# Convolution feed-forward's first pair by itself and its weight splits four tiles ahead; mLSTM's seventh tile, odd layer's softmax weights and output rows in another order

## Chip, cores and metric

The kernel runs as one program on 1 core of one Trainium2 chip. The metric is device time in microseconds (us), the median of 3 runs. One execution of the kernel before was also taken by the hardware profiler; all rows below are of that execution.

## What is computed

A hybrid network of two blocks, 272 tokens (16 meta tokens and 256 of the input) by 1024 features in the first block and 256 tokens in the second, all in fp32:

```
# block 1, two layers: mixer, then convolution feed-forward, each with RMS norms around it
hs = hs + rms_norm(mix, w1);  mix = gated_deltanet(rms_norm(hs)) or mlstm(rms_norm(hs))
def conv_ffn(h, w_up, conv_w, conv_b, w_down):            # FFN_DIM 2816
    u = causal_depthwise_conv(h @ w_up, conv_w) + conv_b  # 3 taps
    gate, up = u[..., :FFN_DIM], u[..., FFN_DIM:]
    return (jax.nn.silu(gate) * up) @ w_down
# block 2, two layers: even (short convolution and windowed attention), odd (GLA and MLA), then SwiGLU
y = concatenate([gla_mixer(...), mla_mixer(...)]) @ od_w_out
x = layer_norm(ALPHA * x + y, g, b)
x = layer_norm(ALPHA * x + swiglu(x, w_gate, w_up, w_down), g, b)
```

## The kernel before

Everything is transposed: features on the 128 partitions, tokens along the free axis. All weights come as one stream of blocks of 128 x 1024 fp32 (512 KB). SyncE loads block n into one of four slots of `raw` once block n - 4 has been split. ScalarE writes the rounded high part (`split_hi`, L376, `whi`), VectorE the rest (`split_lo`, L381, `wlo`), also in four slots; `split_hi` of block n waits until TensorE has used block n - 4. Each product is three matmuls (`three`, L403 to L405): high by high, high by low, low by high. So one block is a tile of 8 x 3 = 24 matmuls.

Phases are of two kinds. In a "tiles" phase (`pe_tiles`: `up0`, `up1`, `ml_in`, `od_in` and others) each block makes one output tile in one of the eight PSUM banks. Its first three tiles are made together in a "wave", operand by operand, as the norm before it delivers operands; `fours_in_wave` puts the norm's sum of squares into that wave, from sums of four operands that VectorE forms (`pair_sum`). In a "wide" phase (`pe_wide`: `down0`, `down1`, `od_out` and others) each block adds to all eight banks, m = 0 to 7. A bank is taken when the counter `bank_free` says that its last reader is done.

The convolution feed-forward's up phases (`up0`, `up1`: 44 blocks, a gate tile and an up tile make a pair, 22 pairs) run on four engines. TensorE makes tile t. VectorE scales tiles t and t+1 by the norm's factor in place (L806, below "the products"); ScalarE makes the first tap and bias of each (L720, `conv_first`); VectorE adds two more taps to each (L728, four instructions, the last of which frees both banks); ScalarE does SiLU (L779); GpSimd multiplies gate by up and splits the result into `hf` (L833, L837, L839). Between these stand the splits of later blocks. `pairs` writes the 22 pairs as a loop of 5 turns with 4 pairs and then 2 pairs in a row. A result's place in `cv` is 2j or 2j + 1 in its turn. The order on VectorE in pair t is

```
            scaled(0)
            scaled(1)
            if f < 2:
                conv_rest(dve, st, a_, f"f{f}_{base}_{j}", tiles, i, 3, FFN_FIRST[f])
            ...
            split_lo(dve, b0 + t + FFN_TAIL, ii)
            split_lo(dve, b0 + t + 1 + FFN_TAIL, ii)
```

with FFN_TAIL = 5 and, on ScalarE, first taps, split t+5, SiLU, split t+6. The blocks before these, tiles 3 and 4, are split in `next_dve` and `next_act` ("fourth", "fifth"). `down0` takes eight banks in the order m = 0 to 7; those of m = 6 and 7 are the ones of tiles 42 and 43.

In the mLSTM layer's `ml_in`, ScalarE computes two rows of gates on 4 partitions in a chain of small activations (`ml_gates_act`, L1756 to L1771) with two table loads; the split of the seventh block (number 6, `split(2)`) stands behind that chain. VectorE (`ml_gates_dve`) splits block 6 before it goes on with the gates' prefix sums (`scan`), between which the products and splits of tiles 3 to 11 stand.

In the odd layer (`odd_pe`, `odd_act`, `odd_dve`, `odd_pool`) MLA's softmax and GLA's decayed scores run beside the tiles of `od_in`. GLA's keys come in six parts (VectorE L2573/L2576 or L2585, ScalarE exponentials, GpSimd product, TensorE scores); `mla_masked` and `mla_weights` are the softmax of two query blocks; TensorE transposes the weights (L2936). `od_out` starts with rows 0 to 2 for a first group of banks, then for a second, then for a third (`FIRST_ROWS`); before a bank's first use `od_banks_read` waits for its last reader in the odd layer: m = 0, 1 for the copies of tiles 15 and 16, m = 2, 3 for GLA's last products on VectorE, m = 4 to 7 for the logarithms on ScalarE (L2768).

Of the kernel before, what the change touches and what calls it, by code (L numbers as in the profile page):

```python
# [285 lines left out]
def build(nc, stream, params, consts, mla, hs_in, out, table):  # L286
# [454 lines left out]
    def pairs(engine, pair, steps_=None):  # L741

        with ExitStack() as loop:
            i = loop.enter_context(engine.Fori(0, 5))
            if steps_:
                loop.enter_context(steps_.repeat(5))
            for j in range(4):
                pair(j, i, 0)
# [15 lines left out]

    def ffn_act(act, f, g0):
        st, v, b0, c0 = S("ffn", "act"), S("ffn", "dve"), FIRST_BLOCK[f"up{f}"], CONV0[f"up{f}"]

# [2450 lines left out]
```

## Time and profile before

| | us |
|---|---|
| three runs, median (lowest to highest) | 1550.36 (1548.39 to 1550.62) |
| the profiled execution, its own time | 1549.72 |
| its span, first to last instruction | 1547.9 |
| TensorE busy | 1475.3 (95%) |
| VectorE busy | 1048.4 (68%) |
| ScalarE busy | 795.9 (51%) |
| GpSimd busy | 280.5 (18%) |
| mean granted clock of TensorE, share of full speed | 0.973 |

TensorE is busy nearly all the time, so what counts is where it stands still and where its clock is at the lower of its two levels. In the chain of work that ended last TensorE holds 66% of the span, VectorE 15%, ScalarE 9%.

### The profile page before, as it was taken

To read this page: it belongs to the slowest core of one execution; us is meant where nothing else is said; L and a number is where in the kernel's file an instruction comes from. 1 tells how busy PE (TensorE), PEld (TensorE's weight loads), DVE (VectorE), ACT (ScalarE), POOL (GpSimd) and SP (SyncE) were. 2 spreads that over 40 slices of the span, in tenths; PEclk is the share of its full clock that TensorE was granted. 3 is DMA by queue.
4 is the path that set the end of the run, shared out by engine and by line. 5 is a ranking of instruction groups with operands and counts; after the bars stand their busy time and mean duration, and the time that the engine had idled before them with its cause. 6 is when DMAs were issued, how large, how long until landed. Compare 5 with 4: busy or idle time off the path is not lost.

```text
span 1547.9 us, 32593 instructions
## 1 busy us (share of the span) xinstructions
PE 1475.3 (95%) x11745; PEld 1417.8 (92%) x11745; DVE 1048.4 (68%) x1751; ACT 795.9 (51%) x1393; POOL 280.5 (18%) x307
## 2 busy tenths in 40 slices
PE   6999969999999898999999899999999998999997
PEld 5997868789999898989999899899999988999997
DVE  4884783656888547756888647868665687686654
ACT  5554532445555447446555436545444477555443
POOL 0201200200455200000355300003330011033300
PEclk9998985999999999999999999999999999999999
DMA  5552230033555553433456554346555453365561
GB/s 202 177 178 84 91 97 1 1 123 109 175 169 181 168 175 95 153 96 123 147 179 178 175 183 145 110 139 203 187 182 187 136 166 109 109 202 186 182 187 59
DMA packets 61142, 222.56 MB, mean 144 GB/s; under 512 B 6784, under 2 KB 7808, under 8 KB 60672
## 3 DMA queue, kind: packets, MB, share of 16 engines
q1 hardware_dynamic: 60912, 220.17, 44.8%
q8 instruction: 61, 1.00, 0.3%
q10 hardware_dynamic: 144, 1.18, 0.2%
q14 instruction: 25, 0.20, 0.0%
HBM read 220.28 MB, written 1.05 MB: 143 GB/s over the span
## 4 chain that ended last, share of the span: by engine, by line
PE 66%; DVE 15%; ACT 9%; issue 7%; DMA 1%; DVEq 1%; ACTq 1%; SPq 0%
PE bank L403 17%; PE bank L404 17%; PE bank L405 17%; ACT whi L376 4%; DVE wlo L381 3%; DVE cv L728 2%; DVE bank L806 2%; ACT cv L720 2%; PE bank L422 1%; PE bank L429 1%; PE bank L423 1%; PE bank L1908 1%; PE bank L587 1%; ACT sq L607 1%; PE bank L1250 1%
## 5 line engine op out<-in xcount | busy, mean ns | idle before, releaser
L381 DVE TENSOR_TENSOR wlo<-raw,whi 128x1024 fp32r<-128x1024 f32 x412 | 519.5, 1265 | 305.3 <-ACT whi L376 304.8
L403 PE MATMUL bank<-xs,whi 128*128 128x258 f32 (+2 forms) x2080 | 601.0, 289 | 6.1 <-DVE wlo L381 5.8
L404 PE MATMUL bank<-xs,whi 128*128 128x258 f32 (+2 forms) x2080 | 593.6, 285 | 0.0
L405 PE MATMUL bank<-xs,wlo 128*128 128x258 f32 (+2 forms) x2080 | 591.2, 284 | 0.0
L376 ACT ACTIVATE whi<-raw 128x1024 fp32r<-128x1024 f32 x412 | 432.7, 1056 | 291.0 <-PE bank L405 282.8
L403 PEld LDWEIGHTS bank<-xs,whi 128*128 128x128 f32 x2080 | 393.8, 189 | 12.1 <-issue 6.0
L405 PEld LDWEIGHTS bank<-xs,wlo 128*128 128x128 f32 x2080 | 394.6, 190 | 0.0
L404 PEld LDWEIGHTS bank<-xs,whi 128*128 128x128 f32 x2080 | 394.2, 190 | 0.4 <-issue 0.2
L403 PE MATMUL bank<-hf,whi 128*128 (+3 forms) x1024 | 294.0, 287 | 10.8 <-DVE cv L728 9.0
L404 PE MATMUL bank<-hf,whi 128*128 (+3 forms) x1024 | 292.6, 286 | 0.0
L405 PE MATMUL bank<-hf,wlo 128*128 (+3 forms) x1024 | 292.5, 286 | 0.0
L403 PEld LDWEIGHTS bank<-hf,whi 128*128 128x128 f32 x1024 | 195.6, 191 | 11.9 <-DVE cv L728 9.4
L404 PEld LDWEIGHTS bank<-hf,whi 128*128 128x128 f32 x1024 | 196.1, 192 | 0.0
L405 PEld LDWEIGHTS bank<-hf,wlo 128*128 128x128 f32 x1024 | 195.8, 191 | 0.0
L728 DVE SCALAR_TENSOR_TENSOR cv<-bank,par,cv 128x271 f32<-128x271 f32 (+4 forms) x272 | 117.7, 488 | 34.8 <-ACT cv L720 34.7
L837 POOL CAST hf<-cv 128x256 f32 (+3 forms) x88 | 67.6, 768 | 383.8 <-DVE cv L814 376.4
L720 ACT ACTIVATE cv<-bank,par 128x272 f32<-128x272 f32 (+1 forms) x120 | 59.6, 546 | 100.8 <-DVE bank L806 84.8
L839 POOL TENSOR_TENSOR hf<-cv,hf 128x256 f32 (+3 forms) x88 | 99.9, 1136 | 16.6 <-POOL hf L837 15.6
L833 POOL TENSOR_TENSOR cv<-cv 128x272 f32<-128x272 f32 (+1 forms) x44 | 53.2, 1209 | 234.8 <-ACT cv L779 234.8
L806 DVE TENSOR_TENSOR bank<-bank,rs 128x256 f32<-128x256 f32 (+2 forms) x176 | 69.8, 426 | 5.6 <-PE bank L405 5.3
L422 PE MATMUL bank<-xs,whi 128*128 128x258 f32 (+2 forms) x192 | 52.1, 300 | 6.1 <-ACT xs L686 5.0
L785 ACT ACTIVATE head_v<-bank 128x1 f32<-128x1 f32 x88 | 14.9, 170 | 79.0 <-DVE bank L806 79.0
(464 smaller groups left out, 1484.7 us busy)
## 6 DMA issues: line engine op xcount, KB each, us to landing
raw<-stream SPq DMA_DIRECT2D x412, 512.0 KB, 3.7
con<-consts SPq DMA_DIRECT2D x1, 1284.5 KB, 7.6
big<-mla ACTq DMA_DIRECT2D x1, 1152.0 KB, 8.0
hs_sb<-hs SPq DMA_DIRECT2D x1, 1088.0 KB, 4.9
y_out<-hs_sb SPq DMA_DIRECT2D x8, 128.0 KB, 2.0
par<-params SPq DMA_DIRECT2D x1, 644.0 KB, 8.7
```

The source lines that it names most:

```text
L376: nc.scalar.activation(whi[:, s, :], raw[:, s, :], ACT.Copy).then_inc(hi_split, 1)
L381: nc.vector.tensor_tensor(wlo[:, s, :], raw[:, s, :], whi[:, s, :].bitcast(F32), ALU.subtract).then_inc(block_split, 1)
L403: nc.tensor.matmul(out_, whi[:, slot, w], hi, start=start, stop=False)
L404: nc.tensor.matmul(out_, whi[:, slot, w], lo, start=False, stop=False)
L405: return nc.tensor.matmul(out_, wlo[:, slot, w], hi, start=False, stop=stop)
L422: mm(o, whi[:, s, w], xs[:, k, T], start=(k == 0), stop=False)
L720: nc.scalar.activation(cv[:, slot, lo:T1], bk[:, lo:T1], ACT.Identity, **args).then_inc(*steps_.mark(f"{tag}{a}"))
L728: ins = nc.vector.scalar_tensor_tensor(o[:, lo + tap:T1], bk[:, lo:T1 - tap], w[:, taps - 1 - tap:taps - tap], o[:, lo + tap:T1], ALU.mult ...
L806: nc.vector.tensor_tensor(u, u, rs[:, 0, FFN_FIRST[f]:T], ALU.mult).then_inc(*st.mark(f"u{f}_{base}_{j}{a}"))
L833: nc.gpsimd.tensor_tensor(h, cv[:, 2 * j, t], h, ALU.mult).then_inc(*st.mark(f"h{f}_{base}_{j}"))
L837: nc.gpsimd.tensor_copy(hi, h).then_inc(*st.mark(f"hi{f}_{base}_{j}"))
L839: nc.gpsimd.tensor_tensor(lo, h, hi.bitcast(F32), ALU.subtract).then_inc(conv_taken, 2)
```

## The change

Five edits. **(1)** In `up0` and `up1` the first pair is written ahead of the loop, which then runs over tiles 2 to 41, and one pair follows. Tile 5's split goes ahead of the first pair's taps. In all later pairs the splits are of blocks t+4 and t+5 instead of t+5 and t+6, and VectorE does that of t+4 between the two products. `down0` and `down1` get one split more in their own list. Places in `cv` follow the tile number. **(2)** In `ml_gates_act` the split of block 6 goes ahead of the chain of gates. **(3)** In the odd layer key part 3 and the low splits of tiles 9, 10 and 11 go behind the softmax; parts are taken in the order 0, 1, 2, 4, 5, 3 on all engines. **(4)** `od_out` starts with banks m = 0, 1, then 4 to 7, then 2, 3. **(5)** The sum of four operands is formed one operand later on VectorE and enters the wave at k = 5 instead of 4, before `up0`, `ml_in`, `up1`, `up2`, `od_in`, `up3`.

```diff
-    FIRST_ROWS = {... "od_out": (3, (range(4, 6), range(4), range(6, 8)))}
+    FIRST_ROWS = {... "od_out": (3, (range(2), range(4, 8), range(2, 4)))}
...
-            if k == 4:
-                sums_pe(pe, name, src, g, ((k - 1, True, False),), T, lo)
+            if k == 5:
+                sums_pe(pe, name, src, g, ((k - 2, True, False),), T, lo)
...
+            if m == 5:
+                four_sum(dve, name, 3, T1, t.start)
...
-    def pairs(engine, pair, steps_=None):
+    def pairs(engine, pair, f, steps_):
+        first = 2 if f < 2 else 0
+        if first:
+            pair(0, None, 0)
         with ExitStack() as loop:
             i = loop.enter_context(engine.Fori(0, 5))
-            if steps_:
-                loop.enter_context(steps_.repeat(5))
+            loop.enter_context(steps_.repeat(5))
             for j in range(4):
-                pair(j, i, 0)
-        for j in range(2):
-            pair(j, None, 40)
+                pair(j, i, first)
+        for j in range((4 - first) // 2):
+            pair(j, None, 40 + first)
...
+    first_pair = lambda i, t: i is None and t == 0
...
+            if f < 2:
+                split_hi(act, b0 + t + (FFN_TAIL if first_pair(i, t) else TAIL), ii)
             act.wait_ge(conv_taken, ii * 8 + (c0 + t + 2))
...
-                split_hi(act, b0 + t + FFN_TAIL, ii)
+                if not first_pair(i, t):
+                    split_hi(act, b0 + t + 1 + TAIL, ii)
...
-                split_hi(act, b0 + t + 1 + FFN_TAIL, ii)
...
             scaled(0)
+            if f < 2:
+                split_lo(dve, b0 + t + (FFN_TAIL if first_pair(i, t) else TAIL), ii)
             scaled(1)
             if f < 2:
                 conv_rest(dve, st, a_, f"f{f}_{base}_{j}", tiles, i, 3, FFN_FIRST[f])
+                if not first_pair(i, t):
+                    split_lo(dve, b0 + t + 1 + TAIL, ii)
...
         A(f_row, bank[g % 8][32:32 + MH, 0:T1], ACT.Copy).then_inc(bank_free, 1)
+        split(2)
...
         A(s_row, s_row, ACT.Ln, bias=1.0).then_inc(*s.mark("lf"))
-        split(2)
...
+    PARTS = (0, 1, 2, 4, 5, 3)
...
-        keys(2, 3)
-        tile(9)
+        keys(2)
+        od_product(dve, 9)
...
-        od_low(dve, 10)
-        od_low(dve, 11)
+        od_low(dve, 9)
         keys(4, 5)
-        tile(12)
+        keys(3)
+        od_product(dve, 12)
+        for t in (10, 11, 12):
+            od_low(dve, t)
...
-        split_all(act, split_hi, "down0", 2, COUNT["down0"] - 3)
+        split_all(act, split_hi, "down0", 1, COUNT["down0"] - 2)
```

What this does to the order on VectorE at the start of `up0`, before (`bank4` to `bank7` hold tiles 0 to 3; L806 is a product, L728 a tap, L381 a low split; register and branch rows are left out):

```order
L806 TENSOR_TENSOR bank4<-bank4,rs 128x272
...
L806 TENSOR_TENSOR bank5<-bank5,rs 128x272
...
L728 SCALAR_TENSOR_TENSOR cv<-bank5,par,cv 128x270
...
L381 TENSOR_TENSOR wlo<-raw,whi 128x1024
...
L381 TENSOR_TENSOR wlo<-raw,whi 128x1024
...
L806 TENSOR_TENSOR bank6<-bank6,rs 128x272
...
L806 TENSOR_TENSOR bank7<-bank7,rs 128x272
```

and after (L818 is now the product, L734 the tap):

```order
L818 TENSOR_TENSOR bank4<-bank4,rs 128x272
L381 TENSOR_TENSOR wlo<-raw,whi 128x1024
L818 TENSOR_TENSOR bank5<-bank5,rs 128x272
...
L734 SCALAR_TENSOR_TENSOR cv<-bank5,par,cv 128x270
...
L818 TENSOR_TENSOR bank6<-bank6,rs 128x272
...
L381 TENSOR_TENSOR wlo<-raw,whi 128x1024
...
L818 TENSOR_TENSOR bank7<-bank7,rs 128x272
```

Of the two splits that stood behind a pair's taps, the first (block 5) stands between that pair's products, the second (block 6) between the next pair's; from the second pair on each pair has one split between its products and one behind its taps.

On ScalarE in `ml_in`, before (L1756 and L1757 copy the two rows of gates out of PSUM, L1759 to L1771 are the chain, L376 is a high split):

```order
L1756 ACTIVATE work<-bank2 4x272
L1757 ACTIVATE work<-bank2 4x272
L1759 ACTIVATE work<-work,par 4x272
...
L1771 ACTIVATE work<-work 4x272
L376 ACTIVATE whi<-raw 128x1024 x4
```

and after:

```order
L1773 ACTIVATE work<-bank2 4x272
L1774 ACTIVATE work<-bank2 4x272
L376 ACTIVATE whi<-raw 128x1024
L1777 ACTIVATE work<-work,par 4x272
...
L1789 ACTIVATE work<-work 4x272
L376 ACTIVATE whi<-raw 128x1024 x3
```

One of the four splits behind the chain moved ahead of it, to where ScalarE waits for VectorE's product with the norm.

On VectorE in the odd layer, before (L2573 and L2576 make a key part, L2243 is a tile's product, L2998 to L3014 the softmax, L2585 parts 4 and 5, L2835 the product with the queries):

```order
L2576 TENSOR_SCALAR y<-y 128x2x256
L2243 TENSOR_TENSOR bank1<-bank1,rs 128x256
L381 TENSOR_TENSOR wlo<-raw,whi 128x1024
L2998 SCALAR_TENSOR_TENSOR work<-bank3,con 128x512
...
L3014 TENSOR_TENSOR work<-work 128x1024
L2243 TENSOR_TENSOR bank1<-bank1,rs 128x256
L381 TENSOR_TENSOR wlo<-raw,whi 128x1024 x2
L2585 TENSOR_TENSOR big<-big 128x128 x8
L2243 TENSOR_TENSOR bank2<-bank2,rs 128x256
L381 TENSOR_TENSOR wlo<-raw,whi 128x1024
L2835 TENSOR_TENSOR big<-big 128x512
```

and after (L2597, L2263, L3020 to L3036, L2606, L2857 in their places):

```order
L2597 TENSOR_SCALAR y<-y 128x2x256
L2263 TENSOR_TENSOR bank1<-bank1,rs 128x256
L3020 SCALAR_TENSOR_TENSOR work<-bank3,con 128x512
...
L3036 TENSOR_TENSOR work<-work 128x1024
L2263 TENSOR_TENSOR bank1<-bank1,rs 128x256
L381 TENSOR_TENSOR wlo<-raw,whi 128x1024
L2606 TENSOR_TENSOR big<-big 128x128 x8
L2594 TENSOR_TENSOR y<-big 128x2x256
L2597 TENSOR_SCALAR y<-y 128x2x256
L2263 TENSOR_TENSOR bank2<-bank2,rs 128x256
L381 TENSOR_TENSOR wlo<-raw,whi 128x1024 x3
L2857 TENSOR_TENSOR big<-big 128x512
```

One split and one key part moved from ahead of the softmax to behind it.

## Rows read from the trace of the kernel before

**Rows 1.** TensorE's timeline, the two starts of down0 and down1 (start, length, what; idle)
```profile
514.66 0.60 PE L403 MATMUL bank<-hf,whi 128*128 128x272 f32 x1 [4.13 <-DVE cv L728]
869.66 0.58 PE L403 MATMUL bank<-hf,whi 128*128 128x256 f32 x1 [4.88 <-DVE cv L728]
```

**Rows 2.** TensorE by windows: stretch, length, busy (matmuls), granted clock, DMA
```profile
514.66:520.20 5.54, 5.54 (x24) 0.50 0.47 150
521.00:526.54 5.54, 5.54 (x47) 1.00 0.42 140
...
1315.51:1318.92 3.41, 3.41 (x19) 0.50 0.02 5
1319.50:1322.91 3.41, 3.41 (x31) 1.00 0.00 0
```

**Rows 3.** The same view: up0 and up1 from tile 5 on, and ml_out
```profile
390.68:508.11 117.43, 117.43 (x937) 1.00 0.56 175
748.04:862.35 114.31, 114.31 (x937) 1.00 0.59 179
...
705.50:723.50 18.00, 18.00 (x153) 1.00 0.55 171
```

**Rows 4.** VectorE's timeline, last pairs of up0
```profile
500.01 0.78 DVE L806 TENSOR_TENSOR bank<-bank,rs 128x272 f32<-128x272 f32 x2
501.44 1.78 DVE L728 SCALAR_TENSOR_TENSOR cv<-bank,par,cv 128x271 f32<-128x271 f32 x4 [0.65 <-ACT cv L720]
...
504.67 1.40 DVE L381 TENSOR_TENSOR wlo<-raw,whi 128x1024 fp32r<-128x1024 f32 x1 [0.32 <-ACT whi L376]
506.00 0.78 DVE L806 TENSOR_TENSOR bank<-bank,rs 128x272 f32<-128x272 f32 x2
...
512.83 1.78 DVE L728 SCALAR_TENSOR_TENSOR cv<-bank,par,cv 128x271 f32<-128x271 f32 x4 [0.36 <-ACT cv L720]
```

**Rows 5.** Timelines of ScalarE and TensorE, start of up0
```profile
385.33 1.28 ACT L3073 ACT_TABLE_LOAD   x1
...
389.45 0.43 ACT L779 ACTIVATE cv<-cv 128x272 f32<-128x272 f32 x1 [0.59 <-DVE cv L728]
...
390.68 0.39 PE L403 MATMUL bank<-xs,whi 128*128 128x272 f32 x1 [0.40 <-DVE wlo L381]
```

**Rows 6.** Timelines of ScalarE, TensorE and VectorE in ml_in
```profile
604.95 0.52 ACT L1759 ACTIVATE work<-work,par 4x272 f32<-4x272 f32 x1 [1.37 <-DVE work L1807]
...
609.10 3.88 ACT L376 ACTIVATE whi<-raw 128x1024 fp32r<-128x1024 f32 x4
...
610.17 1.23 DVE L381 TENSOR_TENSOR wlo<-raw,whi 128x1024 fp32r<-128x1024 f32 x1 [4.55 <-ACT whi L376]
611.31 0.28 DVE L1812 TENSOR_SCALAR work<-work 4x272 f32<-4x272 f32 x1
...
611.45 0.39 PE L403 MATMUL bank<-xs,whi 128*128 128x272 f32 x1 [3.04 <-DVE wlo L381]
...
635.84 0.50 PE L1879 MATMUL bank<-big 128*128 128x272 f32 x1 [0.28 <-DVE work L2067]
```

**Rows 7.** Timelines of VectorE and TensorE in the odd layer
```profile
1276.40 1.65 DVE L381 TENSOR_TENSOR wlo<-raw,whi 128x1024 fp32r<-128x1024 f32 x1 [0.24 <-ACT whi L376]
...
1284.14 0.33 PE L2936 MATMUL bank<-con,work 128*128 128x128 f32 x1 [1.79 <-DVE work L3014]
...
1284.89 1.22 DVE L3010 TENSOR_REDUCE work<-work 128x4 f32<-128x1024 f32 x1 [0.81 <-ACT work L2689]
...
1293.54 1.50 DVE L381 TENSOR_TENSOR wlo<-raw,whi 128x1024 fp32r<-128x1024 f32 x1 [1.40 <-ACT whi L376]
...
1295.83 0.42 DVE L2243 TENSOR_TENSOR bank<-bank,rs 128x256 f32<-128x256 f32 x1
```

**Rows 8.** TensorE's timeline, start of od_out
```profile
1314.36 0.36 PE L403 MATMUL bank<-hf,whi 128*128 128x256 f32 x1 [1.80 <-ACT sq L2768]
```

**Rows 9.** VectorE's timeline, a low split in up2
```profile
1049.46 1.75 DVE L381 TENSOR_TENSOR wlo<-raw,whi 128x1024 fp32r<-128x1024 f32 x1
```

More of the change, by code:

```diff
@@ L475, in build @@
     OD_HALF = (24, 25, 26, 27, 0, 1, 2, 3, 28, 29, 30, 31, 4, 5, 6, 7)
-    FIRST_ROWS = {"ml_out": (2, (range(5), range(5, 8))), "ev_out": (2, (range(2, 8), range(2))), "od_out": (3, (range(4, 6), range(4), range(6, 8)))}
+    FIRST_ROWS = {"ml_out": (2, (range(5), range(5, 8))), "ev_out": (2, (range(2, 8), range(2))), "od_out": (3, (range(2), range(4, 8), range(2, 4)))}
     def pe_wide(pe, phase, g0, ready, bank_ready=lambda pe, b: None):
@@ L646, in pair_sum, with four_sum @@
         nc.vector.tensor_tensor(sq[:, m, lo:T], sq[:, m - 1, lo:T], sq[:, m, lo:T], ALU.add).then_inc(*v.mark(f"{name}_pair{m}"))
+    def four_sum(dve, name, m, T, lo=0):
+        v = S("norm", "dve")
         if m % 4 == 3:
@@ L676, in next_dve @@
                 pair_sum(dve, name, m - 1, T1, t.start)
+            if m == 5:
+                four_sum(dve, name, 3, T1, t.start)
         lo(KC - 1)
         pair_sum(dve, name, KC - 1, T1, t.start)
+        four_sum(dve, name, KC - 1, T1, t.start)
         split_lo(dve, fourth(phase))
@@ L759, in ffn_tiles @@
             w = [None] * 2
-        return [(bank[(g0 + t + a) % 8], 2 * j + a, w[a]) for a in range(2)]
+        return [(bank[(g0 + t + a) % 8], (t + a) % 8, w[a]) for a in range(2)]
     TAIL, FFN_TAIL = 4, 5
     w_bias = head_v[:, 0:8]
+    first_pair = lambda i, t: i is None and t == 0
     def ffn_act(act, f, g0):
@@ L790, in pair @@
                 split_hi(act, b0 + t + 1 + FFN_TAIL, ii)
-        pairs(act, pair, st)
+        pairs(act, pair, f, st)
     def ffn_dve(dve, f, g0):
@@ L815, in pair @@
                                                ALU.add, ALU.mult).then_inc(bank_free, 2)
-            split_lo(dve, b0 + t + FFN_TAIL, ii)
-            split_lo(dve, b0 + t + 1 + FFN_TAIL, ii)
-        pairs(dve, pair, st)
+                split_lo(dve, b0 + t + FFN_TAIL, ii)
+                split_lo(dve, b0 + t + 1 + FFN_TAIL, ii)
+        pairs(dve, pair, f, st)
     def ffn_pool(pool, f, g0):
@@ L826, in pair @@
             ii = 0 if i is None else i
+            t2 = base + 2 * j
             k = base // 2 + j
-            h = cv[:, 2 * j + 1, t]
+            h = cv[:, (t2 + 1) % 8, t]
             hi = hf[:, k if i is None else i * 4 + k, t]
@@ L839, in pair @@
             nc.gpsimd.tensor_tensor(lo, h, hi.bitcast(F32), ALU.subtract).then_inc(conv_taken, 2)
-        pairs(pool, pair, st)
+        pairs(pool, pair, f, st)
     def ffn_ready(f):
@@ L2176, in ln_dve @@
                 pair_sum(dve, name + "v", m - 1, T2)
+            if phase and m == 5:
+                four_sum(dve, name + "v", 3, T2)
         if phase:
@@ L2180, in ln_dve @@
             pair_sum(dve, name + "v", KC - 1, T2)
+            four_sum(dve, name + "v", KC - 1, T2)
         if phase:
@@ L2656, in odd_pe @@
         tile(14)
-        gla_scores_pe(pe, range(PH + 2))
+        gla_scores_pe(pe, PARTS)
         tile(15)
@@ L2741, in odd_act @@
         out_(0)
-        gla_keys_act(act, (4, 5))
+        gla_keys_act(act, (4, 5, 3))
         tile(12)
@@ L2782, in masks @@
         def masks():
-            dve.wait_ge(*m.at(f"s{PH + 1}"))
+            dve.wait_ge(*m.at(f"s{PARTS[-1]}"))
             dve.wait_ge(*pl.at("gp"))
@@ L2859, in odd_pool @@
         pool.wait_ge(*pl.at("gp"))
-        for part in range(PH + 2):
+        for part in PARTS:
             pool.wait_ge(*a_.at(f"k{part}"))
@@ L3086, in _ @@
         ffn_act(act, 1, G["up1"])
-        split_all(act, split_hi, "down1", 2, COUNT["down1"] - 3)
+        split_all(act, split_hi, "down1", 1, COUNT["down1"] - 2)
         nc.scalar.preload_act_table_set(LN_EXP)
@@ L3132, in _ @@
         ffn_dve(dve, 0, G["up0"])
-        split_all(dve, split_lo, "down0", 2, COUNT["down0"] - 3)
+        split_all(dve, split_lo, "down0", 1, COUNT["down0"] - 2)
         post_dve(dve, "post1", G["post1"], 3, lambda: split_lo(dve, used_after("down0") + AHEAD - 1))
@@ L3141, in _ @@
         ffn_dve(dve, 1, G["up1"])
-        split_all(dve, split_lo, "down1", 2, COUNT["down1"] - 3)
+        split_all(dve, split_lo, "down1", 1, COUNT["down1"] - 2)
         post_dve(dve, "post3", G["post3"], 7, lambda: split_lo(dve, used_after("down1") + AHEAD - 1))
```

5 lines of the change are left out of this document (2 added, 3 removed).

## Prediction

> **What bounds the kernel now.** I read the waits of TensorE first, then its timeline at the longest of them, then the other engines' timelines there, and last its granted clock by windows. TensorE runs nearly without a pause; what the change can give back are a few stops in the five places that it touches. The two longest are the starts of `down0` and `down1`: TensorE has done 18 matmuls there (banks m = 0 to 5) and then waits 4.13 and 4.88 us for the last tap of tiles 42 and 43 [rows 1]. Behind each stop the granted clock is 0.50, the lower level of 1.2 GHz: 24 matmuls in 5.54 us where the same length a little later holds 47 [rows 2]. In `ml_in` it waits 3.04 us for the split of block 6 [rows 6], in the odd layer 1.79 us for the softmax weights [rows 7], at the start of `od_out` 1.80 us for logarithms [rows 8], the last again with a stretch at 0.50 behind it [rows 2].
>
> **Why VectorE is late at down0.** In `up0` TensorE needs 117.43 / 937 = 0.1253 us a matmul, 3.01 us a tile, 6.02 us a pair [rows 3]. VectorE's pair lasts from 500.01 to 506.00, 5.99 us, of which 0.65 is a wait for ScalarE's first tap and 0.32 one for its split [rows 4]. The two beats are equal, so VectorE, which starts late because the norm's factor, and on ScalarE a table load, come first [rows 5], never catches up. In `up1` (258 columns) TensorE takes 114.31 / 937 = 0.1220 us a matmul, while the same width in `ml_out` takes 18.00 / 153 = 0.1176, or 0.118 to 0.119 with the cut matmuls at both edges taken off [rows 3]: there VectorE sets the beat, and 936 matmuls lose about 3 us.
>
> **Convolution feed-forward, beat.** Nothing is added or removed but an immediate wait here and there; the splits move. A split needs its slot's tile used, and the product before it needs the same tile, so with the product ahead, and with ScalarE's split beside it, the 0.32 wait is covered. The beat becomes 5.99 - 0.32 = 5.67 at most, and less where the split between the products also covers part of the 0.65. In `up1` it becomes 114.31 / 39 x 2 = 5.86 less 0.32 = 5.54, under the 5.7 that TensorE needs. So VectorE catches up by 0.2 to 0.4 us a pair, some 20 pairs long, and `up1` gains its 3 us (bounds 2 and 4).
>
> **Start.** ScalarE's table load ends at 386.61 [rows 5]. Split 5 (four in a row take 3.88, so 0.97 to 1.05 each [rows 6]) now comes first: done at 387.65, its low part (1.23 [rows 6]) at 388.9. Tile 5 can start at 390.28: the 0.40 wait is gone [rows 5]. But the pair's second product now comes behind that split. From a second product's start to the last tap's end it takes 2.86 in the loop (products end at 500.79, the second is 0.43 long, taps end at 501.44 + 1.78 = 503.22) and 0.29 less outside it, where the wait ahead of the taps is 0.36 and not 0.65: 2.57 [rows 4]. So 388.9 + 2.57 = 391.45. SiLU (0.43 [rows 5]) and split 6 (1.05) follow on ScalarE, then the low part of 1.23 to 1.40 [rows 4, 6]: 394.3. TensorE wants tile 6 at 390.28 + 3.01 = 393.3: a new wait of 1.0. Tile 7 then is due at 397.3, and its split, behind the next pair's taps, ends at 394.3 + 2.57 + 1.23 = 398.1: another 0.8. Tile 8's split is done at about 399.9, due at 401.1: from there on no wait. The start costs +1.4; in `up1`, with 2.86 a tile, both waits are 0.15 longer, +1.6. Bounds: +0.5 (if taps and first taps overlap better) and +2.5 (entering the loop there costs something that no row shows, since so far it lies under a wait).
>
> **End.** Tile 43 ends at 508.11 + 1.4 = 509.5. VectorE has caught up by then; its second product starts at once, and the last tap ends 2.57 later, 512.1. TensorE's 18 matmuls end at 509.5 + 2.42 (514.66 - 4.13 - 508.11) = 511.9. It goes on at 512.1 instead of 514.66: -2.55. In `up1`: 862.35 + 1.6 - 3.0 = 860.95, and 863.5 instead of 869.66: -6.1. With the stops the stretches at 0.50 go: 5.54 x (1 - 24/47) = 2.7 each [rows 2]. What is late next is the same tap, by 0.2 us. Sum of both stages: -2.55 - 6.1 - 5.4 = **-14.05** (bounds -11 and -17).
>
> **mLSTM's seventh tile.** ScalarE idles 1.37 us ahead of L1759 [rows 6]; the split of about 1.0 fits into it and delays nothing. VectorE then has block 6's low part done by 607, ahead of tile 6, and its 4.55 wait becomes one for the chain's last logarithm, which drains as the splits behind it start, 609.1 to 609.2 [rows 6]. So L1812 starts at 609.2 instead of 611.31: 2.1 us. The 3.04 wait of TensorE goes wholly, but not the whole of it is won: between 611.31 and the copies that release L1879 at 635.84 [rows 6] VectorE's timeline has no idle time, so that release moves by 2.1, not by 3.04 and the slow stretch behind it. TensorE will wait some 1.9 us ahead of L1879, and some tenths for blocks 9, 11 and 12. **-2.1** (bounds -0.5, if a slow stretch comes back, and -3).
>
> **Odd layer.** VectorE's softmax loses the key part and the split ahead of it (1.65 and 1.1 us, less a wait for scores); its first weights come some 2.7 sooner, and the 1.79 wait [rows 7] goes. What moved stands behind the softmax now, ahead of tile 13's product at 1295.83, which ScalarE's copies and then the scores wait for. That product: 2.3 sooner for the second softmax (the row at 1284.89; not 2.7, since ScalarE's split ahead of its exponentials now waits for tile 10's end), 2.3 later for what moved in, 1.40 sooner for the wait ahead of the split at 1293.54, which work now fills, and 0.3 to 0.9 later because GpSimd's key products then meet three splits [rows 7]: **-1.0** (bounds +0.3 and -1.8). `od_out`: m = 0 and 1 need nothing that is late; their 18 matmuls last 2.2 us, longer than the 1.80 wait [rows 8], and VectorE's last products come before m = 2. The wait goes, and the stretch at 0.50: 3.41 x (1 - 19/31) = 1.3 [rows 2]. **-3.1** (bounds -1.5 and -3.3).
>
> **Fours.** Same instructions; the sum no longer follows directly on the one that it reads. That is worth a tenth at most ahead of each of the three RMS-norm waves, where TensorE waits for VectorE's operands; nothing cheaper or dearer is to be seen in any row of these groups, so I only bound it: **-0.2** (0 and -0.6).
>
> **Sum.** -14.05 - 2.1 - 1.0 - 3.1 - 0.2 = -20.45. The profiled execution's own time is 1549.72: 1529.3. The median of the three runs is 0.64 above it: 1529.9.
>
> **A rule about ports.** A low split that meets GpSimd work takes 1.40 instead of 1.23 [rows 4, 6], and in `up2` once 1.75 [rows 9]. The Trainium skill, page "SBUF — State Buffer", section "Who interferes with whom", says that a VectorE instruction with two inputs in SBUF and a GpSimd instruction that reads SBUF exclude each other for the whole instruction, whichever started first. The rows agree in sign. By that rule the new order, which sets two splits close together just when GpSimd has three instructions to do, could lengthen both; that is the slower rival below, priced from rows alone.
>
> **Rivals.** *The clock.* New waits of 0.8 to 1.9 us come at tiles 6 and 7 and ahead of L1879. The 1.80 wait [rows 8] has a stretch at 0.50 behind it, so they could too; against it, the 1.79 wait [rows 7] has no such stretch in the clock's list. Price 1.3 to 2.7 at each: 1531.5 to 1536. *No catching up.* If the beat only falls to TensorE's own, the lag stays as it is behind tile 7: tile 5's product would come about 6.5 us behind its tile. Both stages then stop 6.5 us longer at their ends, and `up1` does not gain its 3: 1529.9 + 13 + 3 = 1546. For it speaks that the margin in `up1` is only 0.15 to 0.2 us a pair; against it, that the 0.65 wait shrinks too. *Slower.* If both splits of each pair took 1.75 [rows 9], the beat would be 5.67 + 0.52 + 0.35 = 6.55 in `up0` and 6.4 in `up1`; TensorE would follow VectorE, 0.53 x 21 = 11 and 0.56 x 21 = 12 us more, and the 3 lost: 1529.9 + 26 = 1556. It decides from splits of about 1.66 on the average. Against it: only the second split of a pair shows 1.40 now, the first 1.22. *Not what it says.* If the waits in [rows 1] have another cause than the lag, only the small parts remain: about 1544.
>
> **Chances.** Forecast, 1526 to 1533: 0.67. Clock: 0.18. No catching up: 0.07. Not what it says: 0.04. Slower: 0.04. The range of 1525.5 to 1536 holds the first two and leaves out the rest. Within 0.2% (about what a measurement of this kernel can tell from no change) is 1547.3 to 1553.5: some of the third and fourth, 0.02. Faster 0.95, slower 0.03.
>
> **What would show it.** Right: no idle time over 0.4 us ahead of the first matmul of bank 6 in `down0` and of its like in `down1`, granted clock 1.00 there; `up1`'s 936 matmuls at 0.119 between stops; new waits of 0.8 to 1.2 at tiles 6 and 7; about 1.9 ahead of the first mLSTM scores; no wait at the start of `od_out`. Wrong: VectorE's pair at 6 us or more with splits of 1.5 and over; a stretch at 0.50 behind a new wait; the scores of GLA as late as before against the transposes.

## Result and the profile after

| | before | after |
|---|---|---|
| median (lowest to highest), us | 1549.63 (1548.39 to 1550.62), 4 runs | 1537.28 (1537.12 to 1538.01), 4 runs |
| the profiled execution, its own time | 1549.72 | 1537.17 |
| its span | 1547.9 | 1535.4 |
| TensorE busy | 1475.3 | 1473.1 |

The ratio is 0.9922, 95% interval 0.9904 to 0.9939: 12.4 us faster. The forecast was 20.45 us less, 1529.9; 1537.28 lies 1.3 us above the upper end of the range, 1536.

Both traces can be cut at fixed points of TensorE's program (the first matmul of each wave, and of GLA's gate in the odd layer). This is the time between them, in us; the -0.2 of the fours belongs to no single row:

| from, to | before | after | difference | forecast |
|---|---|---|---|---|
| start, wave of `up0` | 371.63 | 374.61 | +2.98 | 0 |
| wave of `up0`, wave of `ml_in` | 215.21 | 210.03 | -5.18 | -5.25 |
| wave of `ml_in`, wave of `up1` | 142.67 | 140.42 | -2.25 | -2.1 |
| wave of `up1`, wave of `ev_in` | 208.46 | 200.30 | -8.16 | -8.8 |
| to the odd layer's gate | 308.64 | 308.66 | +0.02 | 0 |
| gate, wave of `up3` | 95.89 | 95.93 | +0.04 | -4.1 |
| to the last instruction | 205.42 | 205.43 | +0.01 | 0 |

The three big steps came out. Two did not: the odd layer gained nothing, and 3 us were lost in front of `up0`, where the change touches nothing.

**What came out.** TensorE's timeline of the kernel after, in order: tiles 6 and 7 of `up0`, bank 6 in `down0`, the first mLSTM scores, tiles 6 and 7 of `up1`, bank 6 in `down1` (start, length, what; in brackets the idle time ahead):

```profile
397.13 0.39 PE L403 MATMUL bank<-xs,whi 128*128 128x272 f32 x1 [0.99 <-DVE wlo L381]
400.95 0.39 PE L403 MATMUL bank<-xs,whi 128*128 128x272 f32 x1 [0.56 <-DVE wlo L381]
514.95 0.39 PE L403 MATMUL bank<-hf,whi 128*128 128x272 f32 x1 [0.24 <-DVE cv L734]
631.44 0.50 PE L1896 MATMUL bank<-big 128*128 128x272 f32 x1 [1.49 <-DVE work L2084]
747.01 0.39 PE L403 MATMUL bank<-xs,whi 128*128 128x258 f32 x1 [1.21 <-DVE wlo L381]
750.75 0.39 PE L403 MATMUL bank<-xs,whi 128*128 128x258 f32 x1 [0.60 <-DVE wlo L381]
859.51 0.38 PE L403 MATMUL bank<-hf,whi 128*128 128x256 f32 x1 [0.30 <-DVE cv L734]
```

The waits of 4.13 and 4.88 us [rows 1] are 0.24 and 0.30 now. VectorE has caught up. Near the end of `up0` its timeline shows it waiting for TensorE, and no longer the other way round:

```profile
503.13 1.22 DVE L381 TENSOR_TENSOR wlo<-raw,whi 128x1024 fp32r<-128x1024 f32 x1
504.26 0.45 DVE L818 TENSOR_TENSOR bank<-bank,rs 128x272 f32<-128x272 f32 x1
504.66 1.40 DVE L381 TENSOR_TENSOR wlo<-raw,whi 128x1024 fp32r<-128x1024 f32 x1
506.47 0.45 DVE L818 TENSOR_TENSOR bank<-bank,rs 128x272 f32<-128x272 f32 x1 [0.41 <-PE bank L405]
```

By windows (stretch, length; busy time and instructions of TensorE, its weight loads, VectorE, ScalarE, GpSimd; granted clock, DMA share, GB/s), the middle of `up1` and the start of `down0`: the clock is 1.00 in both, and a matmul of `up1` takes 99.00 / 831 = 0.1191 us where [rows 3] had 0.1220.

```profile
751.00:850.00 99.00, 99.00 (x831) 99.00 (x831) 87.05 (x145) 62.49 (x90) 55.81 (x55) 1.00 0.60 191
514.95:520.20 5.25, 5.25 (x42) 5.25 (x43) 2.41 (x3) 2.53 (x3) 3.31 (x3) 1.00 0.54 170
```

**The odd layer.** TensorE's first scores of GLA and the windows behind them, before:

```profile
1298.52 0.27 PE L2541 MATMUL bank<-big,y 64*64 64x16 f32 x5 [0.43 <-issue]
...
1298.52:1307.52 9.00, 9.00 (x200) 8.81 (x201) 6.62 (x16) 5.69 (x12) 0.00 (x0) 1.00 0.38 118
```

and after; then TensorE's start of `od_out`, which waits no more, and VectorE's and ScalarE's timelines just ahead of the scores:

```profile
1285.27 0.32 PE L2562 MATMUL bank<-big,y 64*64 64x16 f32 x9 [1.54 <-issue]
...
1285.84:1296.08 10.24, 10.24 (x152) 9.86 (x147) 5.24 (x13) 3.32 (x8) 0.24 (x1) 0.50 0.30 98
1285.27:1298.93 13.66, 13.66 (x201) 13.28 (x201) 6.90 (x15) 6.33 (x12) 0.81 (x1) 0.63 0.27 83
...
1303.23 0.47 PE L403 MATMUL bank<-hf,whi 128*128 128x256 f32 x1
```
```profile
1277.77 4.01 DVE L381 TENSOR_TENSOR wlo<-raw,whi 128x1024 fp32r<-128x1024 f32 x3
1281.71 0.95 DVE L2857 TENSOR_TENSOR big<-big 128x512 f32<-128x512 f32 x1
1282.58 0.42 DVE L2263 TENSOR_TENSOR bank<-bank,rs 128x256 f32<-128x256 f32 x1
...
1283.03 0.17 ACT L2252 ACTIVATE head_v<-bank 128x1 f32<-128x1 f32 x1 [2.39 <-DVE bank L2263]
1283.24 0.47 ACT L2254 ACTIVATE big<-bank,head_v 128x256 f32<-128x256 f32 x1
1283.61 0.59 ACT L2714 ACTIVATE mix<-bank 128x512 f32<-128x512 f32 x1
1284.09 1.09 ACT L2768 ACTIVATE big<-bank 128x512 f32<-128x512 f32 x2
```

TensorE is done with tile 14 at 1283.7 and waits 1.54 us (0.43 before). The row says only "issue". What ends just ahead of 1285.27 is ScalarE's copies of GLA's values, at 1285.18; that TensorE waits for these is tested below (values_sooner). They stand behind tile 13's copy, that behind VectorE's product of tile 13, and that behind the three splits and the product with the queries. Then the clock is at 0.50, 1.2 GHz, for 10.24 us, and from the first score to GLA's first output TensorE takes 13.66 us instead of 9.00. By pieces, the layer got 0.66 shorter from its gate to the first score (51.92 to 51.26), 2.12 longer from there to `od_out` (15.83 to 17.95), though the wait of 1.80 there is gone, and 1.42 shorter from `od_out` to the wave of `up3` (28.14 to 26.72), where the old stretch at 0.50 is gone: in sum, nothing.

**The unchanged layers.** By windows, two stretches in the first block's delta-net layer, and TensorE's first matmul of `up0`'s wave; after, then before:

```profile
183.33:186.74 3.41, 3.41 (x16) 3.41 (x17) 3.24 (x10) 0.60 (x1) 0.00 (x0) 0.50 0.49 145
319.87:323.28 3.41, 3.41 (x18) 3.41 (x17) 3.41 (x10) 3.41 (x8) 0.00 (x0) 0.50 0.02 5
...
374.61 0.39 PE L422 MATMUL bank<-xs,whi 128*128 128x272 f32 x1 [0.80 <-ACT xs L692]
```
```profile
183.33:186.74 3.41, 3.41 (x30) 3.41 (x29) 3.27 (x9) 0.70 (x2) 0.00 (x0) 1.00 0.48 151
319.87:323.28 3.41, 3.41 (x29) 3.41 (x28) 3.41 (x11) 2.73 (x5) 0.00 (x0) 1.00 0.00 0
...
371.63 0.39 PE L422 MATMUL bank<-xs,whi 128*128 128x272 f32 x1 [0.80 <-ACT xs L686]
```

The same code has the clock at 0.50 in two places where the execution before had 1.00. In one place (219.8 to 224.3) it is the other way round; in all, the clock is at 0.50 for 77.5 us ahead of the wave, before for 73.1.

### The profile page after: what moved, and what is told of

It reads as the page before. It is cut to its first block, busy times and chain, and to the rows that moved or that the text cites. A ratio compares the mean times of both kernels' runs of the same rounds, so it can differ in the third digit from the quotient of the medians.

```text
span 1535.4 us, 32590 instructions
## 1 busy us (share of the span) xinstructions
PE 1473.1 (96%) x11745; PEld 1416.3 (92%) x11745; DVE 1045.0 (68%) x1751; ACT 800.3 (52%) x1393; POOL 282.8 (18%) x307
## 4 chain that ended last, share of the span: by engine, by line
PE 83%; DVE 9%; ACT 5%; issue 2%; DMA 1%; DVEq 0%; ACTq 0%; SPq 0%
PE bank L403 22%; PE bank L404 22%; PE bank L405 22%; DVE wlo L381 2%; ACT whi L376 1%; PE bank L422 1%; PE bank L429 1%; PE bank L423 1%; PE bank L1925 1%; PE bank L587 1%; ACT sq L607 1%; DVE hs_sb L640 1%; PE bank L1267 1%; DMA par<-params 1%; PE bank L1247 1%
## 5 line engine op out<-in xcount | busy, mean ns | idle before, releaser
L381 DVE TENSOR_TENSOR wlo<-raw,whi 128x1024 fp32r<-128x1024 f32 x412 | 518.2, 1262 | 286.2 <-ACT whi L376 285.1
L376 ACT ACTIVATE whi<-raw 128x1024 fp32r<-128x1024 f32 x412 | 432.9, 1056 | 288.6 <-PE bank L405 273.7
L403 PEld LDWEIGHTS bank<-hf,whi 128*128 128x128 f32 x1024 | 193.3, 189 | 1.2 <-DVE cv L734 1.0
L404 PEld LDWEIGHTS bank<-hf,whi 128*128 128x128 f32 x1024 | 193.7, 189 | 0.1
L734 DVE SCALAR_TENSOR_TENSOR cv<-bank,par,cv 128x271 f32<-128x271 f32 (+4 forms) x272 | 118.4, 486 | 31.9 <-ACT cv L726 31.9
L726 ACT ACTIVATE cv<-bank,par 128x272 f32<-128x272 f32 (+1 forms) x120 | 64.1, 548 | 85.2 <-DVE bank L818 68.6
L856 POOL TENSOR_TENSOR hf<-cv,hf 128x256 f32 (+3 forms) x88 | 103.3, 1173 | 16.6 <-POOL hf L854 15.4
L818 DVE TENSOR_TENSOR bank<-bank,rs 128x256 f32<-128x256 f32 (+2 forms) x176 | 74.3, 430 | 11.3 <-PE bank L405 10.8
```

The source lines that it names most:

```text
L376: nc.scalar.activation(whi[:, s, :], raw[:, s, :], ACT.Copy).then_inc(hi_split, 1)
L381: nc.vector.tensor_tensor(wlo[:, s, :], raw[:, s, :], whi[:, s, :].bitcast(F32), ALU.subtract).then_inc(block_split, 1)
L403: nc.tensor.matmul(out_, whi[:, slot, w], hi, start=start, stop=False)
L404: nc.tensor.matmul(out_, whi[:, slot, w], lo, start=False, stop=False)
L726: nc.scalar.activation(cv[:, slot, lo:T1], bk[:, lo:T1], ACT.Identity, **args).then_inc(*steps_.mark(f"{tag}{a}"))
L734: ins = nc.vector.scalar_tensor_tensor(o[:, lo + tap:T1], bk[:, lo:T1 - tap], w[:, taps - 1 - tap:taps - tap], o[:, lo + tap:T1], ALU.mult ...
```

## Experiments

Theory A: the odd layer's new wait ahead of GLA's scores costs its length and, through the clock behind it, the rest of what the layer gained. Its rivals: the many small matmuls themselves, contention, or chance. The runs came in three groups, each beside the kernel before (medians 1549.49, 1549.51, 1549.39); ratios are against it. A run has four executions, rows_alone and fours_alone have ten, softmax_alone eleven, and changed_fourth one; the profiled execution is one of them.

**values_sooner.** The wait is taken away by moving what it waits for into ScalarE's 2.39 us of idle time.

```diff
-        tile(13)
-        out_(1)
-        act.wait_ge(*m.at("vt"))
-        for j in range(2):
-            A(vg[:, j, :], OD_C[2 + j][:, :], ACT.Copy).then_inc(*a_.mark(f"vt{j}"))
...
+        od_tile_act(act, 13, values)
```

Here `values` is a function with the three removed steps; `od_tile_act` calls it behind tile 13's split.

> The changed kernel, and on ScalarE the second MLA output and the two copies of GLA's values go ahead of tile 13's bias and copy (behind its split), where ScalarE waits 2.39 us for VectorE's product of tile 13. Theory A (the 1.54 us wait ahead of GLA's scores causes the 10.24 us at 0.50 behind it): scores start when tile 14 ends, the wait falls below 0.3, no stretch at 0.50 there, scores to GLA's outputs take about 9.0 us as in the kernel before and not 13.66: -1.4 - 4.7 = -6.1 us against the changed kernel, about 1531.2. Rival B (the slow stretch belongs to the many small matmuls of the scores in their new place, or to the execution, not to the wait): -1.4 alone, about 1535.9, the stretch stays. Rival C (the wait passes on to the last key part, which GpSimd delivers late): a wait of 0.5 to 1.5 inside the scores, about 1537.

Measured: 1531.8 (1531.12 to 1534.06), ratio 0.9891 [0.9873, 0.9908]. ScalarE's output and copies, TensorE's first scores, and the window behind them:

```profile
1280.86 0.59 ACT L2715 ACTIVATE mix<-bank 128x512 f32<-128x512 f32 x1
1281.33 1.08 ACT L2770 ACTIVATE big<-bank 128x512 f32<-128x512 f32 x2
...
1283.98 0.32 PE L2563 MATMUL bank<-big,y 64*64 64x16 f32 x8
...
1283.98:1294.22 10.24, 10.24 (x207) 9.93 (x207) 8.96 (x18) 6.98 (x14) 2.42 (x3) 1.00 0.48 167
```

No wait, clock 1.00 over the same small matmuls; the odd layer takes 90.25 us, not 95.93. So the wait was for these copies. The small matmuls alone do not lower the clock, and nothing is late behind them. That the stretch went with the wait is not proved by this trace alone, since the changed kernel itself has no stretch there in two of its four traces (below); but values_and_two_pairs and all_fixes, which keep this edit, have none there either.

**softmax_order_back, softmax_alone, rows_alone, conv_alone, fours_alone** undo or do one edit (the diffs are the parts of the change). Edit 2 was not run by itself.

> The changed kernel with edit 3 undone: key part 3 and the splits of tiles 9 to 11 ahead of the softmax again, parts in their old order; od_out's new order of banks stays. Theory A: the 1.79 us wait ahead of the first softmax weights is back, the one ahead of GLA's scores is 0.4 again with no stretch at 0.50; the new order of banks in od_out is worth its 3.1: about 1534.2, 3 us less than the changed kernel. Rival (the odd layer's gain is lost whatever the order, by contention or by the clock of that stretch): 1537.3, or 1538 to 1539.

> The kernel before with edit 3 alone (key part 3 and three splits behind the softmax). Theory A (the wait that this edit sets ahead of GLA's scores costs more than the softmax wait that it takes away): a wait of about 1.5 us ahead of the scores, a stretch at 0.50 behind it, the odd layer longer than in the kernel before by what od_out's new order gave in the changed kernel: 1551.5 to 1552.6, slower than before. Rival (edit 3 is worth the 1.0 us of the prediction and only meets with od_out's new order badly): 1548.5.

> The kernel before with edit 4 alone (od_out starts with banks 0, 1, then 4 to 7, then 2, 3). The step of the prediction: the 1.80 us wait ahead of od_out and the stretch at 0.50 behind it go, -3.1 us, about 1546.5. Rival (the wait moves to the second group of banks, which need the same logarithms): -1.3 or less, about 1548.5. Rival (the time comes back as clock elsewhere): about 1549.6.

> The kernel before with edit 1 alone (first pair by itself, splits four tiles ahead). The two up phases gave 5.2 and 8.2 us in the trace of the changed kernel, so 13.4 us below the kernel before: about 1536.2. If the 3 us by which the unchanged layers ahead of up0 are later in the trace of the changed kernel belong to this edit and not to the execution: about 1539.

> The kernel before with edit 5 alone (sums of four operands one operand later). The prediction's step: 0 to -0.6, about 1549.3. Rival: this edit is what makes the layers ahead of up0 3 us later in the changed kernel (up0's first wave at 374.6 instead of 371.6): 1552.5, and the wave at 374.6 here too.

| | median (lowest to highest) | ratio [95%] | what the trace shows |
|---|---|---|---|
| softmax_order_back | 1535.19 (1533.74 to 1535.71) | 0.9906 [0.9890, 0.9923] | softmax weights awaited 2.24 us, a stretch at 0.50 behind; no wait ahead of the scores; odd layer 93.60 |
| softmax_alone | 1550.82 (1548.25 to 1552.83) | 1.0011 [1.0002, 1.0020] | scores awaited 1.55 us, clock 1.00 behind; odd layer 95.08 |
| rows_alone | 1546.1 (1544.91 to 1548.75) | 0.9982 [0.9973, 0.9992] | no wait at `od_out`; odd layer 92.23 |
| conv_alone | 1538.18 (1535.65 to 1538.70) | 0.9930 [0.9913, 0.9946] | `up0` stage 210.15, `up1` stage 200.39 |
| fours_alone | 1549.03 (1546.67 to 1550.25) | 0.9995 [0.9986, 1.0004] | `up0`'s wave at 373.02 |

A stage here runs from one wave to the next, as in the table of the result. Edit 4 is worth its forecast (-3.4 by the medians, -3.1 forecast). Edit 1 gives 215.21 - 210.15 + 208.46 - 200.39 = 13.1 in the stages, 11.3 by the medians. The difference has a sign in the traces: rows_alone and softmax_alone have these stages as in the kernel before, and take 214.22 and 214.27, 208.21 and 207.91. In `up0` their stretch at 0.50 at `down0` lasts 3.41 us, that of the trace of before 6.82. Edit 5 can't be told from nothing. Edit 3 alone is not faster, by the medians it is 1.3 us slower: it exchanges a wait of about 2 us ahead of the softmax weights for one of 1.5 ahead of the scores. Undone in the changed kernel it loses nothing either, 1535.19 beside 1537.28. But the trace of softmax_alone does not show what I expected: there is the wait, and no stretch at 0.50 behind it. The stretch that it has is behind the old wait of `od_out`; TensorE's timeline and windows at both places:

```profile
1299.71 0.49 PE L2542 MATMUL bank<-big,y 64*64 64x16 f32 x20 [1.55 <-issue]
...
1299.71:1303.00 3.29, 3.29 (x153) 3.07 (x153) 1.23 (x1) 3.24 (x8) 0.80 (x1) 1.00 0.54 182
1317.04:1320.45 3.41, 3.41 (x18) 3.41 (x18) 3.21 (x9) 1.60 (x4) 0.00 (x0) 0.50 0.02 5
...
1315.72 0.36 PE L403 MATMUL bank<-hf,whi 128*128 128x256 f32 x1 [1.80 <-ACT sq L2768]
```

And in conv_alone the 1.80 us wait that has a stretch behind it in [rows 8] and [rows 2] has none:

```profile
1301.78 0.36 PE L403 MATMUL bank<-hf,whi 128*128 128x256 f32 x1 [1.80 <-ACT sq L2780]
...
1301.78:1305.19 3.41, 3.41 (x29) 3.41 (x30) 3.22 (x9) 2.45 (x8) 0.00 (x0) 1.00 0.02 5
```

Softmax_alone has the code of before up to the odd layer, and its `up0` wave starts at 375.30, later still than in the kernel after. So the 3 us ahead of `up0` belong to the execution, not to the change. Edit 2 is seen by comparison: the mLSTM layer takes 142.56 to 142.67 us in the five traces without it, and 140.42 or 140.43 in the five that have it and no stretch at 0.50 there.

**changed_again, changed_third, changed_fourth.** Theory A became A2: a wait of this length is followed by a lower clock in some executions only. The changed kernel was run again, unaltered.

> The changed kernel once more, for a second trace. Theory A: the wait of about 1.5 us ahead of GLA's scores and a stretch at 0.50 behind it are there again. For the layers ahead of up0: up0's first wave at 374.6 again if the program sets it, anywhere between 371.6 and 375.5 if the clock's stretches in that part fall by chance. Time 1537.3.

> The changed kernel for a third trace and more times beside the others. Theory A2: the 1.5 us wait ahead of the scores is there; a stretch at 0.50 behind it or not, by chance; where it is, the odd layer takes about 95.9 us from its gate matmul to up3's first wave, where not, about 91.8. Median 1533 to 1538. Rival (the stretch in the first trace was a single event): it is in none of the new traces.

> The changed kernel, one more trace only, for the same two questions: the odd layer at 95.9 us with a stretch at 0.50 behind the wait ahead of the scores, or at 91.8 without; and up0's first wave anywhere between 371.6 and 375.5, later where the granted clock first rises later.

TensorE's first scores and the window behind them in changed_again, then in changed_fourth, there with the same for the first mLSTM scores:

```profile
1285.94 0.27 PE L2562 MATMUL bank<-big,y 64*64 64x16 f32 x5 [1.52 <-issue]
...
1285.94:1296.18 10.24, 10.23 (x207) 9.92 (x208) 7.18 (x16) 6.75 (x13) 0.81 (x1) 1.00 0.34 120
```
```profile
629.33 0.82 PE L1896 MATMUL bank<-big 128*128 128x272 f32 x1 [1.49 <-DVE work L2084]
...
628.97:635.80 6.83, 6.47 (x26) 5.92 (x27) 3.27 (x10) 0.66 (x2) 1.05 (x3) 0.50 0.72 235
1287.74:1294.57 6.83, 6.83 (x91) 6.45 (x87) 3.79 (x10) 2.60 (x6) 0.00 (x0) 0.50 0.30 106
...
1286.42 0.27 PE L2562 MATMUL bank<-big,y 64*64 64x16 f32 x5 [1.55 <-issue]
```

The four traces of one and the same kernel (all in us; the last column is the time less what the wave is later than 371.63, the mLSTM layer longer than 140.42 and the odd layer longer than 91.85):

| trace | time | `up0`'s wave at | mLSTM layer | odd layer | rest |
|---|---|---|---|---|---|
| first | 1537.17 | 374.61 | 140.42 | 95.93 | 1530.1 |
| again | 1533.82 | 375.36 | 140.43 | 91.81 | 1530.1 |
| third | 1532.89 | 374.34 | 140.43 | 91.88 | 1530.1 |
| fourth | 1536.82 | 372.48 | 143.30 | 94.74 | 1530.2 |

All that differs between them lies at three places, and at each the granted clock differs. Behind the first score it costs 4.1 us in the first trace (17.95 from there to `od_out`, where the second and third take 13.85 and 13.86) and 2.6 in the fourth (16.41). The medians were 1534.73 (ratio 0.9905 [0.9890, 0.9921]) and 1533.56 (0.9901 [0.9882, 0.9919]) in the new groups; of all 13 executions of this kernel the median is 1535.75 (1532.83 to 1538.01). In five of the 13 the mean granted clock is 0.979, as in the two traces without a stretch behind a 1.5 us wait, and they take 1532.83 to 1534.04. In eight it is 0.974 or 0.975, as in the other two traces, and they take 1535.63 to 1538.01. All four executions of the first result are of the second kind, four of the nine that followed.

**longer_wait.** The wait is made longer instead of shorter.

```diff
+            for again in range(2):
+                A(vg[:, j, :], OD_C[2 + j][:, :], ACT.Copy).then_inc(*a_.mark(f"again{j}{again}"))
+                act.wait_ge(*a_.at(f"again{j}{again}"))
             A(vg[:, j, :], OD_C[2 + j][:, :], ACT.Copy).then_inc(*a_.mark(f"vt{j}"))
```

> The changed kernel, with each of the two copies of GLA's values on ScalarE made three times, each waiting for the one before: the wait ahead of the scores grows from 1.5 by 4 x 0.6 = 2.4 to about 3.9 us. What stands from the traces so far: behind the 3.02 us wait in ml_in and the 4.1 and 4.9 us waits at down0 and down1 the clock fell in every execution, behind waits of 1.5 to 2.2 only in some (behind the 1.54 wait here: 10.24 us at 0.50 in the first trace of the changed kernel, none in the second). Theory A2 (a longer wait meets the clock's drop nearly always): a stretch at 0.50 behind it, the odd layer longer than the second trace of the changed kernel by 2.4 + 1.5 to 5: 1538.5 to 1542. Rival (the drop in the first trace had another cause than the wait): +2.4 alone, 1537 to 1539, clock 1.00 behind it.

Measured: 1539.92 (1537.64 to 1540.40), ratio 0.9931 [0.9914, 0.9948], the odd layer 98.28. TensorE's first scores and the window:

```profile
1288.75 0.51 PE L2562 MATMUL bank<-big,y 64*64 64x16 f32 x10 [4.07 <-issue]
...
1287.23:1297.47 10.24, 8.72 (x165) 8.37 (x166) 3.79 (x9) 5.35 (x11) 0.00 (x0) 0.50 0.25 85
```

98.28 - 91.85 = 6.4. Of these, 3.0 lie ahead of the first score, where the wait is 2.5 longer, and 3.4 behind it, where the clock is at 0.50, as A2 has it. The stretch begins inside the wait, 1.5 us ahead of its end.

**values_and_two_pairs, all_fixes.** Two more waits that the change had left or made were attacked.

```diff
-        first = 2 if f < 2 else 0
-        if first:
-            pair(0, None, 0)
+        first = 4 if f < 2 else 0
+        for j in range(first // 2):
+            pair(j, None, 0)
...
```

> values_sooner, and in up0 and up1 the first two pairs stand ahead of the loop: the first pair takes the splits of tiles 5 (between its products) and 6 (behind its taps, on ScalarE ahead of SiLU), the second pair only that of tile 7, the loop then runs over tiles 4 to 43. Theory: the waits at tiles 6 and 7 (0.98 and 0.56 us in up0, 1.20 and 0.61 in up1) exist because block 6 is split behind the next pair's product; they go wholly: -3.35, 1531.8 - 3.35 = 1528.4. Rival: VectorE's second pair, later by one split of 1.2 us, delays tile 8 and the ends at down0 and down1 by as much: 1531 to 1532.

Measured: 1532.7 (1530.45 to 1534.54), ratio 0.9896 [0.9881, 0.9911]. The stages of `up0` and `up1` give 0.5 and 0.4 us, not 1.5 and 1.8: the expectation failed, and the rival came nearer. The waits moved to tile 9 of `up0` (0.56) and tiles 8 and 9 of `up1` (0.52 and 0.62), and those at `down0` and `down1` grew from 0.24 and 0.30 to 0.59 and 0.65. The mLSTM layer, unchanged, has a stretch at 0.50 in this trace and takes 141.92. TensorE at tile 9 of `up0`, and ScalarE's split of tile 8, which now stands behind the second pair's SiLU and so behind VectorE's taps:

```profile
404.13 0.39 PE L403 MATMUL bank<-xs,whi 128*128 128x272 f32 x1 [0.56 <-DVE wlo L381]
...
397.34 0.43 ACT L792 ACTIVATE cv<-cv 128x272 f32<-128x272 f32 x1 [1.38 <-DVE cv L734]
397.68 1.04 ACT L376 ACTIVATE whi<-raw 128x1024 fp32r<-128x1024 f32 x1
```

In all_fixes VectorE's split behind tile 11 of `ml_in` also goes behind the copies and weights that the first mLSTM scores wait for:

```diff
-        for t in range(9, 12):
-            ml_tile_dve(dve, t)
+        ml_tile_dve(dve, 9)
+        ml_tile_dve(dve, 10)
+        ml_product(dve, 11)
...
         weights(0)
+        split_lo(dve, FIRST_BLOCK["ml_in"] + 11 + TAIL)
         ml_tile_dve(dve, 12)
```

> values_and_two_pairs, and in the mLSTM layer VectorE's split of tile 11's follower goes behind the copies and the first weights that TensorE's first scores wait for, instead of ahead of them. The 1.49 us wait ahead of these scores falls to about 0.4, so -1.1 against values_and_two_pairs in the trace, and no chance of a stretch at 0.50 there: median 1529.5 to 1531.5. Rival (the split is late for its own tile, three tiles on): a new wait ahead of tile 15, no gain.

Measured: 1528.55 (1528.23 to 1529.87), a little under the forecast, ratio 0.9865 [0.9848, 0.9881], the fastest kernel here. TensorE's first mLSTM scores, and the window:

```profile
627.14 0.50 PE L1897 MATMUL bank<-big 128*128 128x272 f32 x1 [0.35 <-DVE work L2085]
...
628.40:631.81 3.41, 3.41 (x16) 3.41 (x16) 2.82 (x5) 0.32 (x2) 0.51 (x2) 0.50 0.75 267
```

The wait fell from 1.49 to 0.35 and the layer from 141.92 to 140.86, both with a stretch of 3.41 at 0.50. That a stretch is there even now I had not expected.

## Why the prediction was wrong, step by step

- **Start, beat and end of the feed-forward: right, with some luck.** The waits at tiles 6 and 7 were 0.99 and 0.56 (forecast 1.0 and 0.8), 1.21 and 0.60 (1.15 and 0.95); `down0` and `down1` wait 0.24 and 0.30 (0.2); the beat of `up1` is 0.1191 (0.119), and no stretch at 0.50 is left there. The sum is -13.3 for -14.05; of the 0.7 that is missing, 0.6 is in `up1`. The luck: the forecast took the stretch at 0.50 behind the stop at `down0` from one trace. Against rows_alone and softmax_alone, where it is shorter, the two stages gave about 12. *No catching up* and *slower* fell: VectorE waits for TensorE at the end, and its splits took 1.22 and 1.40, 1.3 on the average. The limit of 1.66 in *slower* does not follow from its own terms: 5.67 with two splits of x in place of 1.23 and 1.40 reaches TensorE's 6.02 at x = 1.49, and in `up1` 5.54 reaches 5.7 at about 1.4. The measured splits lie under these too.
- **mLSTM: right in size.** -2.25 for -2.1, with 1.49 and not 1.9 ahead of the scores. In changed_fourth the *clock* rival came true just there: 143.30 instead of 140.42, +2.9, a little over the price named.
- **Odd layer: the step that failed.** It left out a wait that I had in hand, and the clock behind it. I took a wait of 1.79 away ahead of the scores and forecast their inputs only 1.0 sooner: 0.8 of new wait stood in my own numbers, and I booked the 1.0 as a gain without asking for the stop and the clock behind it. The scores moved by 0.66 only, the wait grew from 0.43 to 1.54, and the stretch of 10.24 us at 0.50 behind it cost 4.1 us, all that the layer had gained. The *clock* rival named tiles 6 and 7 (never followed by a lower clock) and the mLSTM scores, not this place, and priced it at 1.3 to 2.7. Where the clock stays at 1.00 the layer takes 91.85, 4.0 less than before, for a forecast of 4.1. But 1.4 of that 4.0 is the old stretch behind the wait at `od_out`, which I took as certain too; two of the four traces with that wait have it, and conv_alone, without it, takes 94.58.
- **Fours: too small to see**, 1549.03 beside 1549.51; no row showed the 0.2 of the forecast, and it can't be told from zero.
- **Unchanged part: a silent term.** I took the layers ahead of `up0` as fixed, at nothing. In 14 traces their end lies between 371.63 and 375.48, whatever the kernel; the trace of before, on which the sum was made, was the earliest. This is 3.0 of the miss of the first trace.

Without the three differences of clock the changed kernel would take 1530.1, the last column of the table of four traces, and the forecast on the same footing is 1549.72 - 20.45 = 1529.3: 0.8 off, of which `up1` is 0.6. But this is a sum of each piece at its best, and no execution had it; the lowest of 13 is 1532.83. The other 7 us of the first trace are 3.0 by the unchanged layers and 4.1 by the clock behind the scores' wait. The first is set by no edit; the second is a chance that the change created, and in the three traces with values_sooner's edit it is gone. Bad luck had a part as well: all four executions of the first result had the lower mean clock, and the median of all 13, 1535.75, lies just inside the range.

**Ports.** The Trainium skill, page "SBUF — State Buffer", section "Who interferes with whom", says that a VectorE instruction with two inputs in SBUF contends with a GpSimd instruction that reads SBUF. The trace of the odd layer agrees: of the three splits that took 4.01 in a row, the first took 1.21, the next two, begun while an instruction of GpSimd ran, 1.48 each, and GpSimd's instructions took 1.44 to 1.49 beside them, 0.65 ahead of them. That is about 0.5 in all, inside the 0.3 to 0.9 of the sum.

## What to carry to other kernels

A stop of the engine that bounds the kernel, here TensorE, costs its length and, with some chance, a stretch at the lower clock behind it. When a change moves work from ahead of one wait to behind it, look for the next place where TensorE arrives early, and price it with both. Price a stretch that a change takes away in the same manner, as a chance, and not as it stands in one trace. A move that exchanges one wait for another is worth little until the second one's input is moved too. For effects of some tenths of a per cent, one trace is not the kernel: cut several traces at fixed points, and compare the pieces.

## What the runs showed of the hardware

TensorE's waits of more than 0.25 us between 380 and 1500 us, in all 14 traces, and how many have a stretch with the granted clock at 0.50 that starts in them or within 2 us behind them:

| length of the wait, us | waits | with a stretch at 0.50 |
|---|---|---|
| 0.25 to 0.7 | 99 | 1 (all_fixes, above) |
| 0.7 to 1.3 | 72 | 0 |
| 1.4 to 2.3 | 36 | 9 |
| 2.9 and more | 14 | 14 |

Every stretch at 0.50 in that part has such a wait. Length is not all: of the 36 waits of 1.4 to 2.3 us, 14 are one and the same wait of the even layer, 1.64 to 1.67 us in every trace, and none of them has a stretch. In the kernel after, TensorE's timeline there and the window behind it:

```profile
957.70 0.33 PE L2309 MATMUL bank<-con,work 128*128 128x128 f32 x1 [1.65 <-DVE work L2489]
...
957.70:961.11 3.41, 3.41 (x29) 3.41 (x30) 3.38 (x4) 1.09 (x2) 0.00 (x0) 1.00 0.31 88
```

At the four other places with such waits (mLSTM scores, softmax weights, GLA's scores, start of `od_out`) it is 9 of 22. There the same wait of the same kernel can have a stretch or not: the scores' wait of 1.52 to 1.55 us has one in two of the changed kernel's four traces, 6.83 and 10.24 us long. What decides it in an execution, and what sets the even layer's wait apart, stays open. Only for the layers ahead of `up0` is there a sign: in the six executions whose clock first rises 15.7 us or later after the start, the clock is at 0.50 for 77.2 to 78.3 us ahead of the wave, and the wave comes at 374.3 to 375.5; in the eight where it rises by 15.0, these are 71.7 to 76.3 us and 371.6 to 373.0.
